# Diagonal and first-level scores by sums of ones, sample values stored as columns, and another order of the opening, in a hybrid decoder step

## The chip, the cores and the metric

The kernel runs on one core of a Trainium2 chip. The metric is the device time of one execution in microseconds, shown as the median of several runs. TensorE (PE) multiplies matrices and accumulates into PSUM; VectorE (DVE) and ScalarE (ACT) work element by element on SBUF and PSUM; GpSimd (POOL) does the same on SBUF; transfers are started by the queues of SyncE (SP) and ACT and carried by 16 DMA engines. The engines run on their own and meet at semaphores.

## The reference

One layer of a decoder for 256 prompt tokens and 8 sample tokens (one new token of each of 8 sequences with carried states). Cut to what the change touches:

```
proj = rms_norm(x) @ w_in                 # columns: retention q,k,v,gate; HGRN2 query,forget,input,gate; merge gates
# retention, per head: S' = gamma*S + k^T v;  o = (q k^T * decay) v + (q*decay) S
# HGRN2, per head, f = forget gate, b = cumsum(log f):
A[n,m] = sum_d q[n,d] * k[m,d] * exp(b[n,d] - b[m,d])     for m <= n
o = A v + (q * exp(b)) S
S' = diag(exp(b_last)) S + (k * exp(b_last - b))^T v
# for a sample token (one step): S' = diag(f) S + k v^T,  o = S'^T q
x = x + merged @ w_out;  x = x + swiglu(rms_norm(x));  y = rms_norm(x)
```

The diagonal of A is A[n,n] = sum_d q[n,d] k[n,d], since the exponential is 1 there. For two neighbours n = m+1 it is sum_d q[n,d] f[n,d] k[m,d].

## The kernel before

Features lie on the partitions, tokens along the free dimension (T = 264: 256 prompt tokens, then 8 sample tokens). Every weight chunk (4 blocks of 128 rows by 256 columns) is loaded by SP into one of four ring slots `raw`, rounded by ACT to `hi` (type fp32r, line 503), and its rest `raw - hi` is written by DVE to `lo` (line 846). PE then makes three products of each block, hi by h_hi, hi by h_lo and lo by h_hi (`use_chunk`, lines 1271 to 1273). A chunk is 24 such matmuls. ACT starts on a chunk when the chunk four places before it has been used.

The first 160 chunks are 8 heads of 20 chunks; head 0 is written out (`first_head` of PE and SP, `head(0, first=True)` of ACT and DVE), heads 1 to 7 are a hardware loop. Between the chunks PE does the small work of attention, `attend(i, h)` with i the chunk in the head (one chunk later in head 0 for stages 13 to 16, by `stage_of`), and in the first chunks of the next head `tail(i, h)`. After that come the merge, `w_out`, and the two feed-forward projections, which the change does not touch. What orders the work is the code of each engine, written by hand, with semaphores between them.

The steps that the change touches, per head:

- Stage 13, PE: keys and values are transposed into token rows (`natural`, line 1298), and the 8 sample columns of the values by `row_of` (line 1303, two transposes). ACT copies the sample rows to `v_row` (line 599) and stores them to DRAM (line 602). Stage 14: ACT reads them back, spread over all partitions, as `v_all` [128, 8 samples, 256] (line 672).
- Stage 15, PE: `row_of` of the HGRN2 input (one transpose), DVE copies it to `hv_row` (line 1071), ACT stores it (line 656) and in stage 16 reads it back as `hv_all` [128, 8, 128] (line 666).
- DVE updates the sample states, S = v_all * k + S, 8 instructions for retention (line 1078) and 8 for HGRN2 (line 1104); each reads the row of one sample, which is contiguous.
- The scores A of 256 tokens in two blocks of 128 are put together from a diagonal and seven levels. POOL (head 0: levels 0 to 3 on POOL, the others on DVE) makes for level n the products `q_lev[n]` and `k_lev[n]` (lines 792 to 822). In stage 16 PE multiplies them (line 1381, seven matmuls) and, for the diagonal, whole 128 by 128 blocks of query and key (line 1375, two matmuls, the second with `hkey_back`, a reversed key that DVE writes at line 949). DVE masks the diagonal out of it (line 1085) and places the levels by predicated copies (line 1097).
- DVE ends the head with `hg_stage` (line 1117); ACT then copies `o_rows` (line 693), which PE transposes in `tail(0, h)` (line 1312) after the first chunk of the next head.

In the opening PE waits for the first 4 tiles of x and of two weight chunks. ACT issues four loads, waits for three small DVE steps, loads its table with an Exp (line 516) and only then rounds x (line 522) and the weights (lines 544, 546); DVE makes the rests (lines 861, 870).

## Time and profile before

| | us |
|---|---|
| median of 3 runs (1743.85 to 1744.68) | 1744.54 |
| the profiled execution | 1744.08 |
| its span, first to last instruction | 1742.1 |
| PE busy | 1726.6 |
| DVE busy | 1064.9 |
| ACT busy | 799.0 |
| POOL busy | 247.3 |
| one head of the loop (heads 1 to 7) | 67.68 |

The span is cut into 40 slices on the profile page; PE is busy by 90% or more in each, at a granted clock of 90% or more in each. The DMA engines are busiest in the first slice (314 GB/s) and move 175 to 257 GB/s in nearly all others. The table is read like this: PE fills the span but for 15.5 us, so time is won only where PE has less to do or waits less; the other engines' busy time counts only where PE waits for it.

### The profile page before, as it was taken

What the parts mean: (1) busy time and instruction counts of PE and PEld (TensorE: products, weight loads), DVE (VectorE), ACT (ScalarE), POOL (GpSimd) and SP (SyncE); (2) the same over time, 40 slices, a digit from 0 to 9 for tenths busy, and PEclk for the clock granted to TensorE, in tenths of its full rate; (3) what the DMA queues carried; (4) which work ended last, traced back from release to release, by engine and by line L of the source; (5) the groups of instructions that cost most, each with busy time, mean ns of one, the idle gap of its engine ahead of it and who ended that gap; (6) DMA issues with size and microseconds to landing.
All of it is one profiled execution on the core that took longest, in us unless ns stands there. A gap on an engine that the chain in (4) does not pass through costs nothing.

```text
span 1742.1 us, 37526 instructions
## 1 busy us (share of the span) xinstructions
PE 1726.6 (99%) x14460; PEld 1712.0 (98%) x14460; DVE 1064.9 (61%) x1267; ACT 799.0 (46%) x995; POOL 247.3 (14%) x344
## 2 busy tenths in 40 slices
PE   9999999999999999999999999999999999999997
PEld 9999999999999999999999999999999999999997
DVE  7867766766766755555566655555555555545444
ACT  7465465565564633444434443444444443333332
POOL 0372461551642000000000000000000000000000
PEclk9999999999999999999999999999999999999999
DMA  9867767777677555555566556655555556555553
GB/s 314 257 214 239 228 206 248 224 226 241 208 232 232 177 186 182 182 181 181 181 209 205 180 180 188 183 182 179 182 181 181 180 180 187 184 184 175 189 182 111
DMA packets 393656, 346.78 MB, mean 199 GB/s; under 512 B 13184, under 2 KB 388864, under 8 KB 392576
## 3 DMA queue, kind: packets, MB, share of 16 engines
q1 hardware_dynamic: 371136, 318.71, 59.6%
q10 hardware_dynamic: 22464, 27.27, 4.4%
q8 instruction: 41, 0.67, 0.2%
q14 instruction: 15, 0.12, 0.0%
HBM read 329.51 MB, written 16.42 MB: 199 GB/s over the span
## 4 chain that ended last, share of the span: by engine, by line
PE 95%; DVE 2%; POOL 1%; DMA 1%; issue 0%; SPq 0%; ACT 0%; DVEq 0%; ACTq 0%
PE pA L1271 15%; PE pA L1273 14%; PE pA L1272 14%; PE pB L1271 13%; PE pB L1273 13%; PE pB L1272 13%; PE p L1271 3%; PE p L1273 3%; PE p L1272 3%; DMA raw<-in_w_in 1%; PE p L1381 1%; PE p L1407 1%; PE p L1298 0%; DVE lo L846 0%; PE p L1356 0%
## 5 line engine op out<-in xcount | busy, mean ns | idle before, releaser
L846 DVE TENSOR_TENSOR lo<-raw,hi 128x1024 fp32r<-128x1024 f32 x564 | 701.5, 1247 | 541.9 <-ACT hi L503 535.8
L503 ACT CAST hi<-raw 128x1024 fp32r<-128x1024 f32 x564 | 590.7, 1048 | 700.4 <-PE pA L1273 322.1
L1271 PE MATMUL pA<-h_hi,hi 128*128 128x264 f32 x1680 | 481.0, 286 | 1.4 <-issue 1.1
L1273 PE MATMUL pA<-h_hi,lo 128*128 128x264 f32 x1680 | 475.5, 283 | 0.0
L1272 PE MATMUL pA<-h_lo,hi 128*128 128x264 f32 x1680 | 475.5, 283 | 0.0
L1271 PE MATMUL pB<-h_hi,hi 128*128 128x264 f32 x1464 | 417.4, 285 | 0.2 <-DVE lo L846 0.2
L1273 PE MATMUL pB<-h_hi,lo 128*128 128x264 f32 x1464 | 414.5, 283 | 0.0
L1272 PE MATMUL pB<-h_lo,hi 128*128 128x264 f32 x1464 | 414.4, 283 | 0.0
L1271 PEld LDWEIGHTS pA<-h_hi,hi 128*128 128x128 f32 x1680 | 315.9, 188 | 7.9 <-issue 6.3
L1272 PEld LDWEIGHTS pA<-h_lo,hi 128*128 128x128 f32 x1680 | 316.0, 188 | 0.0
L1273 PEld LDWEIGHTS pA<-h_hi,lo 128*128 128x128 f32 x1680 | 315.8, 188 | 0.0
L1271 PEld LDWEIGHTS pB<-h_hi,hi 128*128 128x128 f32 x1464 | 275.3, 188 | 0.7 <-DVE lo L846 0.4
L1272 PEld LDWEIGHTS pB<-h_lo,hi 128*128 128x128 f32 x1464 | 275.3, 188 | 0.2
L1273 PEld LDWEIGHTS pB<-h_hi,lo 128*128 128x128 f32 x1464 | 275.2, 188 | 0.0
L832 POOL TENSOR_TENSOR x<-x,vec 128x528 f32<-128x528 f32 x8 | 12.2, 1523 | 1185.3 <-DVE sq L1245 1158.0
L1271 PE MATMUL pB<-hid_hi,hi 128*128 128x264 f32 x352 | 99.8, 284 | 0.0
L1271 PE MATMUL pA<-hid_hi,hi 128*128 128x264 f32 x352 | 99.7, 283 | 0.0
L1273 PE MATMUL pB<-hid_hi,lo 128*128 128x264 f32 x352 | 99.6, 283 | 0.0
L1272 PE MATMUL pB<-hid_lo,hi 128*128 128x264 f32 x352 | 99.6, 283 | 0.0
L1272 PE MATMUL pA<-hid_lo,hi 128*128 128x264 f32 x352 | 99.6, 283 | 0.0
L1273 PE MATMUL pA<-hid_hi,lo 128*128 128x264 f32 x352 | 99.5, 283 | 0.0
L1271 PE MATMUL p<-ro_hi,hi 128*128 128x264 f32 x256 | 72.6, 284 | 0.0
(274 smaller groups left out, 2373.2 us busy)
## 6 DMA issues: line engine op xcount, KB each, us to landing
raw<-in_w_fin SPq DMA_DIRECT2D x176, 512.0 KB, 3.5
raw<-in_w_in SPq DMA_DIRECT2D x128, 512.0 KB, 3.7
raw<-in_w_in SPq DMA_DIRECT2D x188, 256.0 KB, 4.2
raw<-in_w_fout SPq DMA_DIRECT2D x88, 512.0 KB, 3.9
raw<-in_w_ret SPq DMA_DIRECT2D x32, 512.0 KB, 4.3
raw<-in_w_out SPq DMA_DIRECT2D x32, 512.0 KB, 4.5
S_ret<-in_s_ret SPq DMA_DIRECT2D x32, 256.0 KB, 3.8
v_all<-v_rows ACTq DMA_DIRECT2D x8, 1024.0 KB, 6.4
```

Source lines behind the costliest of these rows:

```text
L503: copy(hi[s], raw[s]).then_inc(hi_done, 1)
L832: tt(x2[:, 2 * g:2 * g + 2, :], x2[:, 2 * g:2 * g + 2, :], vec[:, V_FINAL + 2 * g:V_FINAL + 2 * g + 2].rearrange("p (k a) -> p k a", a=1). ...
L846: tt(lo[s], raw[s], hi[s].bitcast(F32), ALU.subtract).then_inc(split_done, 1)
L1271: mm(outs[t][:, ::-1], w_hi, a_hi[:, kt, ::-1], start=(kt == 0), stop=False)
L1272: mm(outs[t][:, ::-1], w_hi, a_lo[:, kt, ::-1], start=False, stop=False)
L1273: last = mm(outs[t][:, ::-1], w_lo, a_hi[:, kt, ::-1], start=False, stop=(kt == CK * n - 1))
L1381: last = mm(p56[:, n // 4, (n % 4) * P:(n % 4) * P + P], k_lev[n][:], q_lev[n][:], start=True, stop=True)
L1407: last = mm(p7[32 * g:32 * g + 32, 0, cols], rows[:, 32 * b:32 * b + 32], state[:, b, :], start=(r == 0), stop=(r == 1), tile_position=(0, ...
```

## The change

It has three parts.

*Scores.* The diagonal is made elementwise: DVE multiplies query by key (256 columns of the new tile `dots`), POOL multiplies `q_lev[0]` by the even keys (128 more columns, in place of the two `k_lev[0]` products). ACT rounds the 384 columns to `dots_hi`, DVE makes the rest `dots_lo`, and PE multiplies both by a matrix of ones in fp32r, which sums over the partitions and gives the sum in every row. The two block matmuls, the matmul of level 0 and `hkey_back` go away. Level 0 is read from `p4` instead of `p56`, and `p4` is given free by the first predicated copy.

*Sample values as columns.* The three `row_of` transposes, the copies `v_row` and `hv_row` go away. ACT stores the sample columns of `vT` and `hig` as they stand, 8 floats of each partition, so the arrays in DRAM hold the samples innermost, and `v_all` and `hv_all` are now [128, 256, 8] and [128, 128, 8]: a row of one sample is read with a step of 8 floats. The store of `vT` is issued in chunk 11 (before: chunk 13), that of `hig` ahead of `hval_back`.

*Opening.* ACT issues two loads instead of four and then loads the table with an Exp of one element; the Exp of the lower bounds comes after the first four tiles. SP takes over the two loads and issues all of them in the order in which they are used.

```diff
@@ first_head of SP
-                load_x_tile(0)
-                load_x_tile(1)
-                for k in range(1, 4):
-                    if k > 1:
-                        load_x_tile(k)
+                for k in range(4):
+                    load_x_tile(k)
+                    if k:
                         sp.dma_start(first_slot(0, k), first_tiles(k, HQ)).then_inc(first_a[k], 16)
                     sp.dma_start(first_slot(1, k), first_tiles(k, RQ)).then_inc(first_b[k], 16)
@@ opening of ACT
             act.dma_start(first_slot(0, 0), first_tiles(0, HQ)).then_inc(first_a[0], 16)
-            act.dma_start(first_slot(1, 0), first_tiles(0, RQ)).then_inc(first_b[0], 16)
-            act.dma_start(first_slot(0, 1), first_tiles(1, HQ)).then_inc(first_a[1], 16)
+            act.wait_ge(setup_done, 1)
+            fn(table_load[:, 0:1], epsilon[:], ACT.Exp)
...
-            act.wait_ge(lb_max, 3)
-            fn(lb_tmp[:, 1:3, :], lb_tmp[:, 1:3, :], ACT.Exp).then_inc(lb_exp, 1)
@@ head of ACT
-                        copy(v_row[0:NS], p56[0:NS, 1, 0:RV]).then_inc(v_row_done, 1)
...
+                    if i == (11 if first else 8):
+                        act.wait_ge(dots_done, h + 1)
+                        act.wait_ge(products, h * steps + 4)
+                        copy(dots_hi[:], dots[:]).then_inc(dots_hi_done, 1)
...
+                    if i == 11:
+                        act.wait_ge(a_free, h * 3 + 3)
+                        act.dma_start(v_dram[bass.ds(h, 1)].rearrange("h a p b -> p (h a) b"), vT[:, :, NP:T]
+                                      ).then_inc(v_row_out, 16)
@@ levels of POOL
+                    if i == 0:
+                        step(tt(dots[:, NP:].rearrange("p (b s) -> p b s", s=1),
+                                q_lev[0][:].rearrange("p (b s) -> p b s", s=1), k0, ALU.mult))
@@ head of DVE
-                ts(hkey_back[:], z_nsig[:, P:NP][:, ::-1], omlb[:, bass.ds(h, 1)], None, ALU.mult).then_inc(hkey_turned, 1)
                 dve.wait_ge(forget_done, h * 3 + 3)
+                tt(dots[:, 0:NP], hquery[:, 0:NP], hkey[:, 0:NP], ALU.mult).then_inc(dots_done, 1)
...
+                    if i == (12 if first else 9):
+                        dve.wait_ge(dots_hi_done, h + 1)
+                        tt(dots_lo[:], dots[:], dots_hi[:].bitcast(F32), ALU.subtract).then_inc(dots_split, 1)
...
-                        nc.vector.tensor_copy(hv_row[0:NS], p7[0:NS, 0, 384:512])
...
-                            last = stt(S_ret[:, b, :], v_all[:, b, :], qk[:, 1, NP + b:NP + b + 1], S_ret[:, b, :],
+                            last = stt(S_ret[:, b, :], v_all[:, :, b], qk[:, 1, NP + b:NP + b + 1], S_ret[:, b, :],
...
-                            last = stt(S_hg[:, b, :], hv_all[:, b, :], hkey[:, NP + b:NP + b + 1], S_hg[:, b, :],
+                            last = stt(S_hg[:, b, :], hv_all[:, :, b], hkey[:, NP + b:NP + b + 1], S_hg[:, b, :],
@@ attend of PE
-                        row_of(p56[0:NS, 1, e * 128:e * 128 + 128], vT[:, e, NP:T])
...
-                    row_of(p7[0:NS, 0, 384:512], hig[:, 0, NP:T]).then_inc(p7_full, 1)
...
-                    for b in range(2):
-                        last = mm(p4[:, 0, b * P:b * P + P], hkey_back[:] if b else hkey[:, 0:P],
-                                  hquery[:, b * P:b * P + P], start=True, stop=True)
-                    last.then_inc(p4_full, 1)
+                    pe.wait_ge(dots_split, h + 1)
+                    mm(p4[:, 0, 0:3 * P], ones_r[:], dots_hi[:], start=True, stop=False)
+                    mm(p4[:, 0, 0:3 * P], ones_r[:], dots_lo[:], start=False, stop=True).then_inc(p4_full, 1)
...
-                    for n in range(NLEV):
+                    for n in range(1, NLEV):
```

PE, stage 16 of head 0, before (`p` stands for the PSUM tiles p4, p56 and p7, `cst` for the identity):

```order
L1298 MATMUL p<-cst,hig 128x128
L1298 MATMUL p<-cst,hval_back 128x128
L1298 MATMUL p<-cst,rg_sig 128x128 x2
L1375 MATMUL p<-hquery,hkey 128x128
L1375 MATMUL p<-hquery,hkey_back 128x128
L1381 MATMUL p<-q_lev,k_lev 128x128 x7
```

And after:

```order
L1308 MATMUL p<-cst,hig 128x128
L1308 MATMUL p<-cst,hval_back 128x128
L1308 MATMUL p<-cst,rg_sig 128x128 x2
L1378 MATMUL p<-dots_hi,ones_r 128x384
L1379 MATMUL p<-dots_lo,ones_r 128x384
L1383 MATMUL p<-q_lev,k_lev 128x128 x6
```

Three matmuls of 128 columns have become two of 384 columns; the three transposes of line 1303, which stood in stages 13 and 15, have no counterpart.

ACT in head 0, chunks 11 to 14, before (the casts of 128x4x256 are the rounding of a chunk):

```order
L503 CAST hi<-raw 128x4x256 x4
L631 ACTIVATE S_ret<-S_ret,cst 128x2048
L503 CAST hi<-raw 128x4x256
L593 ACTIVATE kd_nat<-p,cst 128x128 x2
L599 COPY v_row<-p 8x256
L600 COPY v_nat<-p 128x512
L602 DMA v_rows<-v_row 8x256
```

And after:

```order
L502 CAST hi<-raw 128x4x256 x3
L621 CAST dots_hi<-dots 128x384
L628 DMA v_rows<-vT 128x2x8
L502 CAST hi<-raw 128x4x256
L634 ACTIVATE S_ret<-S_ret,cst 128x2048
L502 CAST hi<-raw 128x4x256
L594 ACTIVATE kd_nat<-p,cst 128x128 x2
L598 COPY v_nat<-p 128x512
```

The rounding of `dots` and the store of the sample values, with its wait for `vT`, now stand two chunks earlier, ahead of the rounding of chunk 16.

ACT in the opening, before:

```order
L506 DMA vec<-in_vectors 128x65
L507 DMA raw<-in_w_in 128x2x128
L508 DMA raw<-in_w_in 128x2x128
L509 DMA raw<-in_w_in 128x2x128
L516 ACT_TABLE_LOAD
L516 ACTIVATE lb_tmp<-lb_tmp 128x16
L522 ACTIVATE h_hi<-x_in,vec 128x264
```

And after:

```order
L505 DMA vec<-in_vectors 128x65
L506 DMA raw<-in_w_in 128x2x128
L508 ACT_TABLE_LOAD
L508 ACTIVATE table_load<-epsilon 128x1
L519 ACTIVATE h_hi<-x_in,vec 128x264
```

Two loads have left the ACT queue ahead of the table load, and with the one-element Exp the table load no longer waits for DVE.

## Rows read from the trace of the kernel before

**Rows 1.** The page: busy time of PE and its weight loads.
```profile
PE 1726.6 (99%) x14460; PEld 1712.0 (98%) x14460; DVE 1064.9 (61%) x1267; ACT 799.0 (46%) x995; POOL 247.3 (14%) x344
```

**Rows 2.** Stretch, us; busy of PE, PEld, DVE, ACT, POOL; clock, DMA share, GB/s.
```profile
0.00:87.61 87.61, 82.75 (x673) 79.32 (x673) 70.08 (x132) 55.87 (x93) 19.10 (x28) 1.00 0.93 284
87.61:155.29 67.68, 67.68 (x582) 66.23 (x581) 46.93 (x68) 37.98 (x59) 30.86 (x44) 1.00 0.75 229
15.00:20.00 5.00, 5.00 (x44) 5.00 (x43) 3.57 (x5) 4.73 (x8) 0.00 (x0) 1.00 1.11 341
```

**Rows 3.** Chain of work in the third head: start us, its us, what.
```profile
187.87 0.11 PE p L1303
...
196.09 0.43 PE p L1361 x2
...
199.96 0.45 PE p L1375 x4
200.41 1.56 PE p L1381 x14
...
202.10 0.12 PE pA L1272
...
216.28 0.33 PE p L1312 x3
```

**Rows 4.** Timeline of DVE, end of the third head: start, us, work, [idle before].
```profile
198.65 3.26 DVE L1078 SCALAR_TENSOR_TENSOR S_ret<-v_all,qk,S_ret 128x256 f32<-128x256 f32 x8 [1.03 <-DMA v_all<-v_rows]
...
207.44 2.18 DVE L1104 SCALAR_TENSOR_TENSOR S_hg<-hv_all,hkey,S_hg 128x128 f32<-128x128 f32 x8
...
210.90 0.71 DVE L1015 TENSOR_TENSOR rg_gate<-pA,rms_inv 128x528 f32<-128x528 f32 x1
211.98 1.23 DVE L846 TENSOR_TENSOR lo<-raw,hi 128x1024 fp32r<-128x1024 f32 x1 [0.37 <-ACT hi L503]
...
214.14 0.35 DVE L1117 SCALAR_TENSOR_TENSOR hg_stage<-hg_mid,run_f,pB 128x128 f32<-128x128 f32 x1
```

**Rows 5.** Timeline of ACT in the third head (ACTq: its DMA issues).
```profile
189.16 0.31 ACTq L602 DMA_DIRECT2D v_rows<-v_row  x1
...
192.02 0.43 ACTq L672 DMA_DIRECT2D v_all<-v_rows  x1
...
215.04 0.48 ACT L693 COPY o_rows<-p 128x384 f32<-128x384 f32 x1 [2.29 <-DVE hg_stage L1117]
```

**Rows 6.** Duration of one instruction of three DVE lines, ns least/median/most.
```profile
L1097 DVE COPY_PREDICATED hg_scores<-cst,p x56: 297/306/455, 70.6 to 544.4; 128x128 f32<-128x128 int32 x56
...
L925 DVE COPY oT<-p x8: 167/168/169, 83.1 to 557.0; 128x16 f32<-128x16 f32 x8
...
L927 DVE COPY ohT<-p x8: 155/156/158, 83.2 to 557.1; 128x8 f32<-128x8 f32 x8
```

**Rows 7.** Timeline of the opening, ACT and PE.
```profile
3.03 1.28 ACT L516 ACT_TABLE_LOAD   x1 [3.03 <-issue]
...
15.27 1.05 ACT L503 CAST hi<-raw 128x1024 fp32r<-128x1024 f32 x1 [0.27 <-issue]
...
5.96 0.36 PE L1416 MATMUL pA<-h_hi,hi 128*128 128x264 f32 x1 [1.31 <-DVE lo L870]
...
21.43 0.39 PE L1271 MATMUL pA<-h_hi,hi 128*128 128x264 f32 x1 [0.29 <-DVE h_lo L861]
```

**Rows 8.** Timeline of the end of head 0, POOL, DVE and PE.
```profile
42.36 0.35 POOL L809 TENSOR_TENSOR k_lev<-hkey,run_g 128x64 f32<-128x64 f32 x1
...
43.10 1.39 POOL L812 TENSOR_TENSOR run_g<-run_g,run_f 128x128 f32<-128x128 f32 x1
...
59.56 0.29 DVE L975 TENSOR_TENSOR q_lev<-hquery,run_f 128x128 f32<-128x128 f32 x1 [0.82 <-POOL run_f L813]
...
65.19 0.27 DVE L1071 COPY hv_row<-p 8x128 f32<-8x128 f32 x1
...
80.70 0.54 PE L1312 MATMUL p<-cst,o_rows 128*128 128x128 f32 x3 [0.16 <-ACT o_rows L693]
```

More of the change, by code:

```diff
@@ L163, in build @@
         hkey = alloc(heads, "hkey", [P, T])
-        hkey_back = alloc(heads, "hkey_back", [P, P])
+        dots = alloc(heads, "dots", [P, 3 * P])
+        dots_lo = alloc(heads, "dots_lo", [P, 3 * P], F32R)
+        dots_hi = alloc(heads, "dots_hi", [P, 3 * P], F32R)
         hval_back = alloc(heads, "hval_back", [P, P])
@@ L175, in build @@
         v_nat = alloc(heads, "v_nat", [P, 2, RV])
[L176 to L178 removed]
+        hv_all = alloc(heads, "hv_all", [P, HV, NS])
         kd_nat = alloc(heads, "kd_nat", [P, 2, DK])
@@ L192, in build @@
         S_hg = alloc(heads, "S_hg", [P, NS, HV])
-        k_lev = [alloc(heads, f"k_lev{i}", [P, P]) for i in range(NLEV)]
+        k_lev = [None] + [alloc(heads, f"k_lev{i}", [P, P]) for i in range(1, NLEV)]
         run_f = alloc(heads, "run_f", [P, NP])
@@ L1299, in natural @@
                 return last
-            def row_of(out, samples):
-                return transpose(out, samples, c_ident)
             def tail(i, h):
```

73 lines of the change are left out of this document (35 added, 38 removed).

## Prediction

> **What bounds the kernel now.** I read the busy times of the page first: PE is busy for 1726.6 us of the 1742.1 us span, no other engine for more than 61% [rows 1]. Then the stretches: a loop head lasts 67.68 us and PE is busy for all 67.68 of it, while DVE is busy for 46.93, ACT for 37.98 and POOL for 30.86; head 0 with the opening lasts 87.61 us with 82.75 busy [rows 2]. So in heads 1 to 7 a matmul less is time less, as long as nobody else becomes late, and in head 0 it depends on who ends the waits. The chain of waits gives the price of one PE step without the overlap of the pipeline, so I take PE's prices from it [rows 3]. The timelines of DVE, ACT and PE at a head's end show how much room the other engines have [rows 3 to 5], and those of the opening and of the end of head 0 who waits for whom there [rows 7, 8].
>
> **PE's work per head.** Out go three transposes of line 1303 at 0.11 us, 0.33; the two block matmuls of line 1375, four records in 0.45; and one of the seven level matmuls, 2 of the 14 records of line 1381, 1.56 * 2/14 = 0.22 [rows 3]. Together 1.00 us. In come two matmuls of 384 columns. The trace has none of that width. The operands are fp32r, and the nearest row is line 1272, 264 fp32r columns in 0.12 us; by columns that is 0.12 * 384/264 = 0.175 each, 0.35 for both. The other bound is the fp32 row, line 1361, 256 columns in 0.43, which would make 0.65 each and 1.29 for both [rows 3]. I take 0.35, the row of the same type. Net 0.65 us less per head, 0.43 of it (0.11 + 0.45 + 0.22 - 0.35) after stage 14; by the other bound a head has 0.29 us more work than before.
>
> **Steps that others get or lose.** ACT gets `dots_hi` (384 columns; the copy of 384 in line 693 took 0.48 [rows 5]) and loses `v_row`; DVE gets a product of 256 and a difference of 384 columns (each below the 0.71 of 528 columns in line 1015 [rows 4]) and loses `hkey_back` and `hv_row` (0.27 [rows 8]). In the loop they stand at chunks 3 to 9 of a head, seven chunks before PE asks for `dots_split`, and DVE is idle 20.8 us and ACT 29.7 us of each head [rows 2], so I cost them at nothing; without that cover they would cost at most 0.48 + 2 * 0.71 = 1.9 us a head. POOL swaps two products of 64 columns for one of 128, done long before PE's stage 16 in the loop.
>
> The new wait of ACT for `vT` in chunk 11 has the rounding of chunk 16 queued behind it, and behind that DVE's `lo` and SP's next load. In the loop `vT` is written while ACT rounds chunk 15, so it costs nothing. In head 0 DVE is behind its chunks and ACT will stand there for a few us, so that chunks 16 and 17 are rounded later; PE reaches a chunk about four chunks after the ring is filled, 96 matmuls of 0.12 or 11.5 us [rows 3], and does not see it. The store of the samples becomes 256 pieces of 32 bytes in place of 8 rows; its price is not in the trace. Before it was issued at 189.16 and the reading back at 192.02, which leaves 2.9 us [rows 5]; now it is issued two chunks earlier, 48 matmuls of 0.12 or 5.8 us [rows 3], so it may last three times as long before `v_all` is late. The `v_all` issue itself waits for stage 14 as before; DVE waits 1.03 us for the landing [rows 4], and that stays.
>
> **The strided reads.** The 16 state updates now read every eighth float. Their number of elements per head is 8 * 256 + 8 * 128 = 3072. Contiguous they take 1.05 ns an element: the eight of line 1078 take 1.08 us more than the eight of line 1104 for 1024 elements more [rows 4]. No row shows DVE reading SBUF with this step. Bounds: nothing from below (fewer bytes are not read, so no gain). From above, line 1097 writes into runs of 1, 2, 4 and more floats, otherwise the same 128 columns, and takes 455 ns at most against 306 in the middle [rows 6], 1.16 ns an element, taken as the price of the shortest runs: x = 3.6 us a head. Between them, lines 925 and 927 read PSUM with a step of 32 floats: 16 elements 168 ns, 8 elements 156 [rows 6], 1.5 ns for one more, 0.45 above the contiguous price: x = 1.4 us.
>
> What x costs: DVE's chain from 198.65 to the end of `hg_stage` at 214.49 has two gaps, 0.37 before 211.98 and about 0.14 before 210.90, both waits for PE's chunk, which now comes 0.43 earlier, so only 0.1 is left. Behind it `o_rows` ends at 215.52 and PE takes it at 216.28 [rows 3 to 5], 0.76 of room. So 0.8 us of x a head is free, and what is beyond stalls PE one for one.
>
> I take x at 0, or anywhere below 0.8. Line 1097 is a masked write, not a read, and its middle value shows that jumps between runs of four floats and more cost nothing; 12 ns between lines 925 and 927 may as well be a second run of the output. It is the weakest step. On this step two pages of the Trainium skill pull in opposite directions. The Trainium skill's page Advanced Engine Details and Errata, section SBUF Cachelines, says that SBUF has lines of 16 bytes and that an access pattern with a new line at every access is penalised; at 32 bytes a step that is the third rival below. The Trainium skill's page VectorE: DVE Perf Modes, section Mode 1× (REGULAR), says that the baseline mode assumes nothing, odd strides included, and gives one result per cycle; that is my x = 0. No row here shows which of the two holds.
>
> **Opening.** ACT loads its table at 3.03 and PE starts at 5.96 [rows 7]. Two DMA issues fewer and no wait for DVE may bring that forward by up to 1 us. I count nothing of it: PE stands again at 21.43 for `h_lo` [rows 7], made by an ACT that is busy 4.73 of the 5 us before, and ACT itself had waited at 15.27 for chunk 4 while the DMA engines were full (share 1.11, 341 GB/s) [rows 2, 7]. The bytes ahead of chunk 4 are the same, so PE only waits longer at 21.43. Bounds: 0.5 us later (SP now issues 11 small loads before the first big one) and 0.5 earlier.
>
> **Head 0.** From 59.56 on it runs at DVE's pace: DVE waits 0.82 us for POOL, and PE waits for `o_rows` at 80.70 [rows 8]. PE's own 0.65 is therefore not won here. `hv_row` takes 0.27 off DVE's chain; POOL's level 0 may take from 0.4 less to 0.7 more, since its two products took 0.74 together and one of 128 columns 1.39 at its slowest [rows 8]. I take 0 for both, with 0.7 either way.
>
> **Sum.** 7 * 0.65 = 4.55 us less: 1744.08 (the profiled execution, span plus 1.98) - 4.55 = 1739.5; the median of the runs shown is 0.46 above that execution, so 1740.0. As a function of the strided price: 1740.0 + 7 * max(0, x - 0.8) + x, the last x because head 0 has no room.
>
> **Rivals.** (1) Everything as forecast, but head 0 and the opening give their share too: 0.65 + 0.5 less, 1738.9. Against it stands PE's wait at 80.70; it lies inside my own range. (2) A small price of strides eats the gain: with x = 1.4 the formula gives 1740.0 + 4.2 + 1.4 = 1745.6. For it: lines 925 and 927. (3) DVE takes the place of PE: each strided element costs one cycle more or so (1.05 to 1.16 ns, line 1097), x = 3.2 to 3.6, 1760 to 1763. It ends slower than before from x = 1.3 on, 0.41 ns an element. Place: lines 1078 and 1104; then `hg_stage` and `o_rows` are late and PE stands at the head of each head. (4) The wide matmuls run at the fp32 price: 7 * 0.29 = 2.0 more than before, 1746.5; the fp32r rows speak against it. That the change does not do what it says is true of the opening in my forecast already.
>
> **How the numbers follow.** A measurement of this kernel can tell about 0.2%, 3.5 us, from no change. Forecast with rival 1: 0.55, 1738.3 to 1741. Rival 2, with values on both sides of the time before: 0.20, 1741 to 1749. Rival 3: 0.22, 1749 to 1764. Rival 4: 0.03. Range 1738.3 to 1753: it leaves out the upper 0.17 of rival 3 and 0.02 below. The forecast's own range is 1738.3 to 1741. Faster by over 0.2% (below 1741.0): 0.55 and a little of rival 2, 0.56. Within: 0.19. Slower (above 1748.0): 0.25.
>
> **What the profile would show.** Right: loop heads of 67.03 us with PE still busy throughout, two records of about 0.17 at the ones matmuls, lines of the state updates at 3.3 and 2.2 us for eight, PE starting before 5.5 and standing longer at about 21. Wrong: state updates of 4.5 us or more for eight, a PE wait for `o_rows` in every head (rivals 2, 3); ones matmuls of 0.6 (4); a longer wait of DVE for `v_all` (the store of 32-byte pieces).

## The result, and the profile after

The kernel got slower: 1753.73 us (median of 6 runs, 1751.8 to 1754.51) against 1744.61 before, ratio 1.005 with the interval [1.004, 1.006]. The forecast was 1740.0, its range ended at 1753.0. The profiled execution of after took 1751.8 us, span 1750.0; it is the fastest of the six, 1.9 below their median, so that its trace shows 7.9 of the 9.1 us.

The busy times of the page of after, against [rows 1]: PE has fewer instructions and is busy for 2.4 us less, in a span that is 7.9 us longer.

```profile
PE 1724.2 (99%) x14404; PEld 1708.6 (98%) x14404; DVE 1087.5 (62%) x1268; ACT 801.3 (46%) x996; POOL 256.2 (15%) x336
```

Where the 7.9 us are is told by one PE line that every loop head has at its start, the head sums of the squared outputs (line 1320 before, 1326 after). Its row gives, after the durations, the start of its first and its last record. First before, then after:

```profile
L1320 PE MATMUL p<-o_sq,head_mean x32: 386/412/437, 86.9 to 561.0; 128*64 128x264 f32 x32
```

```profile
L1326 PE MATMUL p<-o_sq,head_mean x32: 386/412/437, 90.7 to 568.8; 128*64 128x264 f32 x32
```

The opening with head 0 became 3.8 us longer (86.9 to 90.7); the seven loop heads lasted 474.1 and now 478.1, 4.0 longer; what follows is the same (1181.1 and 1181.2; the last of the 40 slices of before lies there, in which PE is busy by 70 to 80% and not by 90% as in the others). The forecast had the loop heads 4.55 shorter. The opening with head 0, then the first loop head in the view of stretches, to be held against [rows 2]:

```profile
0.00:91.40 91.40, 82.88 (x666) 79.38 (x666) 73.82 (x133) 56.33 (x94) 18.26 (x27) 1.00 0.89 272
91.40:159.80 68.40, 67.25 (x573) 65.69 (x573) 49.76 (x68) 38.13 (x59) 32.24 (x43) 1.00 0.75 224
```

PE is busy for 67.25 us in this head, but the head takes 68.40: for the first time PE stands in a loop head, for 1.15 us. The waits of PE say for whom (line, tile, engine it waited for; us in total, times, longest):

```profile
PE pA L1281 <- DVE rg_gate L1023: 4.5, 6, 1.1
PE p L1318 <- ACT o_rows L696: 2.1, 8, 0.3
PE p L1418 <- DVE lo L877: 2.1, 1, 2.1
PE p L1409 <- DVE S_hg L1114: 1.7, 1, 1.7
```

Rows one and two are the loop heads (and once, 0.2 us, head 0), row three the opening, row four head 0. DVE at the end of the third head, to be held against [rows 4]:

```profile
202.07 4.94 DVE L1086 SCALAR_TENSOR_TENSOR S_ret<-v_all,qk,S_ret 128x256 f32<-128x256 f32 x8
...
212.54 2.99 DVE L1114 SCALAR_TENSOR_TENSOR S_hg<-hv_all,hkey,S_hg 128x128 f32<-128x128 f32 x8
...
216.55 0.73 DVE L1023 TENSOR_TENSOR rg_gate<-pA,rms_inv 128x528 f32<-128x528 f32 x1
217.17 1.24 DVE L851 TENSOR_TENSOR lo<-raw,hi 128x1024 fp32r<-128x1024 f32 x1
...
219.33 0.37 DVE L1127 SCALAR_TENSOR_TENSOR hg_stage<-hg_mid,run_f,pB 128x128 f32<-128x128 f32 x1
```

The state updates that read every eighth float take 4.94 us for eight where they took 3.26, and 2.99 where they took 2.18: 2.49 us more a head. That is the x of the prediction, 0.81 ns for each of the 3072 elements. DVE has no gap left from there to `hg_stage`, and `rg_gate`, which frees `pair_a` for the next head's first chunk, is late.

How late depends on when `v_all` lands. In the third head DVE did not wait for it; in the fourth it waited for 1.00 us, in the sixth not at all. The state updates of these two heads, each with PE's line at the start of the next head:

```profile
270.85 4.90 DVE L1086 SCALAR_TENSOR_TENSOR S_ret<-v_all,qk,S_ret 128x256 f32<-128x256 f32 x8 [1.00 <-DMA v_all<-v_rows]
295.81 0.67 PE L1326 MATMUL p<-o_sq,head_mean 128*64 128x264 f32 x4
407.19 4.90 DVE L1086 SCALAR_TENSOR_TENSOR S_ret<-v_all,qk,S_ret 128x256 f32<-128x256 f32 x8
432.19 0.67 PE L1326 MATMUL p<-o_sq,head_mean 128*64 128x264 f32 x4
```

Between the two rows lie 24.96 and 25.00 us, and 24.9 to 25.0 in each of the seven loop heads, while the heads themselves take from 67.68 to 68.71. In before every loop head takes 67.68, whenever its updates begin. So in after the loop heads run at DVE's pace from the state updates on, and DVE's wait for `v_all` (3.7 us in all, 5.4 in before), which cost nothing before, now counts in full.

PE's new matmuls in the same head (start, duration with the pipeline):

```profile
203.99 0.42 PE L1378 MATMUL p<-dots_hi,ones_r 128*128 128x384 f32 x1
204.25 0.34 PE L1379 MATMUL p<-dots_lo,ones_r 128*128 128x384 f32 x1
204.42 1.50 PE L1383 MATMUL p<-q_lev,k_lev 128*128 128x128 f32 x12
```

From start to start they take 0.26 and 0.17 us, 0.43 for both where 0.35 was forecast and 1.29 was the bound of fp32.

In head 0 DVE works without a gap from the last levels to `hg_stage`. Its rows, against [rows 8]:

```profile
61.13 0.28 DVE L983 TENSOR_TENSOR q_lev<-hquery,run_f 128x128 f32<-128x128 f32 x1
...
67.08 4.93 DVE L1086 SCALAR_TENSOR_TENSOR S_ret<-v_all,qk,S_ret 128x256 f32<-128x256 f32 x8
...
77.50 2.92 DVE L1114 SCALAR_TENSOR_TENSOR S_hg<-hv_all,hkey,S_hg 128x128 f32<-128x128 f32 x8
```

and one of ACT and one of PE there:

```profile
52.18 1.05 ACT L502 CAST hi<-raw 128x1024 fp32r<-128x1024 f32 x1 [4.61 <-DVE vT L1007]
...
84.48 0.54 PE L1318 MATMUL p<-cst,o_rows 128*128 128x128 f32 x3 [0.16 <-ACT o_rows L696]
```

ACT stands for `vT` as forecast, 4.61 us. The last levels begin at 61.13 in place of 59.56, 1.57 later, and PE takes `o_rows` at 84.48 in place of 80.70, 3.78 later: 2.2 us are added between the two. Most of the 1.57 is there early: `rms_inv` is made at 36.18, and before at 34.81, 1.37 later.

### The profile page after: what moved, and what is told of

The parts are those of the page before. It is cut to its first block, busy times and chain, and to the rows that moved or that the text cites. A ratio compares the mean times of both kernels' runs of the same rounds, so it can differ in the third digit from the quotient of the medians.

```text
span 1750.0 us, 37423 instructions
## 1 busy us (share of the span) xinstructions
PE 1724.2 (99%) x14404; PEld 1708.6 (98%) x14404; DVE 1087.5 (62%) x1268; ACT 801.3 (46%) x996; POOL 256.2 (15%) x336
## 4 chain that ended last, share of the span: by engine, by line
PE 67%; DVE 1%; issue 0%; DVEq 0%; ACT 0%; ACTq 0%
PE pB L1281 10%; PE pB L1283 10%; PE pA L1281 10%; PE pB L1282 10%; PE pA L1283 10%; PE pA L1282 10%; PE p L1281 3%; PE p L1283 3%; PE p L1282 3%; DVE x L1264 0%; DVE S_hg L1114 0%; DVE hg_scores L1105 0%; DVE rms_inv L911 0%; DVE lo L851 0%; PE p L1560 0%
```

## The experiments

The theory after this reading: the strided reads cost 2.5 us a head, part of that is free and the rest stalls PE; the opening loses about 1.2 us because one queue issues nearly all of its loads. The table holds all runs. The loop heads are the difference of the two starts of that PE line in each kernel; a single trace of the opening moves by up to 1.2 us (the last levels of head 0 begin at 61.13 in after and at 62.36 in e13, which has the same opening), and where the loop heads run at DVE's pace, they move with the landing of `v_all`, by 2 us between e7 and e8, whose loops are the same.

| run | us, median | ratio to before, interval | first, last start | loop heads |
|---|---|---|---|---|
| before | 1744.61 | | 86.9, 561.0 | 474.1 |
| after | 1753.73 | 1.005 [1.004, 1.006] | 90.7, 568.8 | 478.1 |
| e1 scores alone | 1742.35 | 0.9987 [0.9978, 0.9996] | 87.7, 559.5 | 471.8 |
| e2 columns alone | 1753.2 | 1.0053 [1.0039, 1.0067] | 89.4, 570.0 | 480.6 |
| e3 opening alone | 1745.38 | 1.0007 [0.9998, 1.0016] | 88.1, 562.2 | 474.1 |
| e4 early table alone | 1744.52 | 1.0001 [0.9991, 1.001] | 86.8, 560.8 | 474.0 |
| e5 steps 1 to 8 | 1747.12 (one run) | | 88.9, 564.0 | 475.1 |
| e6 pieces of 4 bytes | 1837.44 | 1.0539 [1.0521, 1.0556] | 104.6, 653.1 | 548.5 |
| e7 after, DVE's order | 1745.26 | 1.0004 [0.9995, 1.0014] | 89.6, 563.2 | 473.6 |
| e8 the same, two queues | 1743.44 | 0.9993 [0.9984, 1.0003] | 89.1, 560.7 | 471.6 |
| e9 scores, order, two queues | 1741.03 | 0.998 [0.9971, 0.9989] | 86.7, 558.5 | 471.8 |
| e10 hv as columns | 1744.42 | 0.9999 [0.999, 1.0008] | 88.2, 561.5 | 473.3 |
| e11 v as columns | 1747.38 | 1.0016 [1.0007, 1.0025] | 88.2, 564.1 | 475.9 |
| e12 e9 with hv as columns | 1741.09 | 0.998 [0.997, 0.9989] | 87.2, 558.3 | 471.1 |
| e13 after, read contiguously | 1741.16 | 0.9981 [0.9972, 0.999] | 89.6, 559.1 | 469.5 |
| e14 the same, two queues | 1739.93 | 0.9974 [0.9964, 0.9984] | 87.2, 556.7 | 469.5 |

**The three parts apart.** e1 puts the scores part alone on the kernel before; its core is

```diff
-                    for b in range(2):
-                        last = mm(p4[:, 0, b * P:b * P + P], hkey_back[:] if b else hkey[:, 0:P],
-                                  hquery[:, b * P:b * P + P], start=True, stop=True)
-                    last.then_inc(p4_full, 1)
+                    pe.wait_ge(dots_split, h + 1)
+                    mm(p4[:, 0, 0:3 * P], ones_r[:], dots_hi[:], start=True, stop=False)
+                    mm(p4[:, 0, 0:3 * P], ones_r[:], dots_lo[:], start=False, stop=True).then_inc(p4_full, 1)
```

> The kernel before with the scores part alone: dots, ones matmuls and six level matmuls; samples as rows, state updates contiguous, opening as before. Out go two block matmuls (0.45 us) and one level matmul (0.22), in come two ones matmuls, which the run of after has at 0.17 to 0.26 us apart; so PE has 0.2 to 0.3 us less per head. Theory (the reads with a step of 32 bytes make DVE late, nothing else does): with them gone the whole gain stays in the seven loop heads, 1.4 to 2.3 us less, ratio 0.9987 to 0.9992, the state updates back at 3.3 and 2.2 us for eight, and no wait of PE for rg_gate. Rival (the wait for dots in DVE and ACT, not the strides, makes rg_gate late): PE waits about 1 us for rg_gate in each loop head as in after, and the time is 4 to 6 us above before.

Measured 2.2 us below before, loop heads 2.3 shorter, 0.33 each, and no wait of PE in them. The scores part does what it was counted for, and its new waits are not the loss.

e2 puts the columns part alone there:

```diff
-                            last = stt(S_ret[:, b, :], v_all[:, b, :], qk[:, 1, NP + b:NP + b + 1], S_ret[:, b, :],
+                            last = stt(S_ret[:, b, :], v_all[:, :, b], qk[:, 1, NP + b:NP + b + 1], S_ret[:, b, :],
...
-                        row_of(p56[0:NS, 1, e * 128:e * 128 + 128], vT[:, e, NP:T])
```

> The kernel before with the columns part alone: three transposes of PE less (0.33 us a head), samples stored and read as columns, 16 state updates with a step of 32 bytes. Theory (the strided reads cost about 2.5 us a head, 0.8 of it free, and DVE then sets a head's pace, so that PE's smaller gain changes nothing): DVE's own chain is that of after, so a loop head lasts as in after, 0.57 us more than before, 4.0 us in seven; head 0 pays about 2.4 more: 6 to 7 us above before, ratio 1.0035 to 1.004, with a PE wait for rg_gate of about 0.8 to 0.9 us in each loop head. Rival (the scores' new work on DVE, ACT and POOL is part of the lateness): less than 3 us above before, and little or no wait for rg_gate.

Measured 8.6 us above before, where 6 to 7 were expected. The first start is 2.5 later, as expected. The loop heads pay 6.5, 2.5 more than in after. The theory that DVE sets a head's pace and PE's gain is lost in it holds all the same: from the state updates to the next head's start e2 takes 24.9 to 25.0 us, as after does with 0.3 us less work for PE. What differs is when the updates begin in a head, 0.40 us later here on average (DVE waits for `v_all` for 5.9 us, 3.7 in after); why, the traces do not show. The medians say the same: after is 0.5 above e2 with an opening that costs 0.8 in e3, so beside the columns the scores are worth little (0.3 us) and not the 2.2 of e1. Measured by PE's own work, the stall is 6.5/7 + 0.33 = 1.26 a head here and 4.0/7 + 0.65 = 1.22 in the trace of after. The waits of PE in this run:

```profile
PE pA L1264 <- DVE rg_gate L1011: 4.8, 7, 0.9
```

e3 is the opening alone:

```diff
-                load_x_tile(0)
-                load_x_tile(1)
-                for k in range(1, 4):
-                    if k > 1:
-                        load_x_tile(k)
+                for k in range(4):
+                    load_x_tile(k)
+                    if k:
                         sp.dma_start(first_slot(0, k), first_tiles(k, HQ)).then_inc(first_a[k], 16)
...
-            act.dma_start(first_slot(1, 0), first_tiles(0, RQ)).then_inc(first_b[0], 16)
-            act.dma_start(first_slot(0, 1), first_tiles(1, HQ)).then_inc(first_a[1], 16)
+            act.wait_ge(setup_done, 1)
+            fn(table_load[:, 0:1], epsilon[:], ACT.Exp)
```

> The kernel before with the opening part alone: early table load, the first small loads all but one of the weights on SP's queue. Theory (one queue issues a load of 128 KB about every 0.5 us, the DMA engines are then at 0.82 to 0.88 instead of 1.0, chunk 2 comes back 2 us later): PE starts 1.3 us earlier, waits 2 us for lo at chunk 2, and everything behind is 1.0 to 1.5 us later, ratio 1.0006 to 1.0009. Rival (the bytes ahead of chunk 4 are the same, so PE waits for chunk 4 as before; the lateness seen in after comes from head 0): within 0.5 us of before, rms_inv and hquery at the times of before.

and e4 is its early table load alone, with the issues of ACT and SP as before:

```diff
             act.dma_start(first_slot(0, 1), first_tiles(1, HQ)).then_inc(first_a[1], 16)
+            act.wait_ge(setup_done, 1)
+            fn(table_load[:, 0:1], epsilon[:], ACT.Exp)
...
-            act.wait_ge(lb_max, 3)
-            fn(lb_tmp[:, 1:3, :], lb_tmp[:, 1:3, :], ACT.Exp).then_inc(lb_exp, 1)
```

> The kernel before with the early table load alone, the loads on two queues as before. Theory (of the opening part only the single queue costs time, and PE stands again for chunk 4 whatever it does before): PE starts about 0.35 us earlier than before, chunk 2 is rounded at about 10.3 us as before, and the time is within 0.5 us of before, so 0.7 to 1.5 us below the run with the whole opening part. Rival (the real Exp, moved behind the first four tiles, is what delays chunk 2 and DVE): chunk 2 rounded at 12 us or later and the time 1.0 to 1.5 us above before, as with the whole opening part.

e3 is 0.8 us above before, with an interval that still holds no change, and 1.2 later at the first start in the trace, where `rms_inv` comes at 35.90 (before 34.81). e4 is where before is, with `rms_inv` at 34.53: neither the early table nor the moved Exp does anything for the end. What differs is who issues. Some rows of SP's queue in after (start, duration of the issue):

```profile
4.85 0.47 SPq L375 DMA_DIRECT2D x_in<-in_xT  x1
5.36 0.43 SPq L415 DMA_DIRECT2D raw<-in_w_in  x1
5.83 0.47 SPq L416 DMA_DIRECT2D raw<-in_w_in  x1
6.35 0.47 SPq L380 DMA_DIRECT2D raw<-in_w_in  x1
```

A load every 0.5 us, so chunk 2 (line 380) is issued at 6.35; before at 5.33. The DMA engines then run below what they did. The same three stretches (the last two columns are their share and GB/s), after and then before:

```profile
4.00:6.00 2.00, 2.00 (x13) 2.00 (x13) 1.39 (x4) 1.20 (x4) 0.00 (x0) 1.00 0.82 233
6.00:8.00 2.00, 1.93 (x16) 1.74 (x15) 1.31 (x4) 1.56 (x5) 0.00 (x0) 1.00 0.88 255
8.00:10.00 2.00, 2.00 (x17) 1.82 (x17) 1.58 (x4) 1.50 (x5) 0.00 (x0) 1.00 0.87 260
```

```profile
4.00:6.00 2.00, 0.69 (x6) 0.53 (x5) 0.83 (x2) 1.46 (x5) 0.00 (x0) 1.00 1.07 307
6.00:8.00 2.00, 1.90 (x14) 1.72 (x15) 1.71 (x5) 1.83 (x6) 0.00 (x0) 1.00 1.01 296
8.00:10.00 2.00, 2.00 (x18) 2.00 (x18) 2.00 (x6) 1.52 (x5) 0.00 (x0) 1.00 1.04 323
```

Some 360 KB less arrive in these six microseconds ((74 + 41 + 63) GB/s for 2 us each). ACT rounds chunk 2 at 12.36 after 2.23 us of waiting for it (before at 10.37), and PE, which started at 4.66 in place of 5.96, stands for 2.12 us until 13.75:

```profile
12.36 0.62 ACT L533 CAST hi<-raw 128x512 fp32r<-128x512 f32 x1 [2.23 <-DMA raw<-in_w_in]
```

**The price of a step.** e5 gives each of the 16 updates a line and a pattern of its own:

```diff
-                        for b in range(NS):
-                            last = stt(S_ret[:, b, :], v_all[:, b, :], qk[:, 1, NP + b:NP + b + 1], S_ret[:, b, :],
-                                       ALU.mult, ALU.add)
+                        va = v_all[:].rearrange("p b e -> p (b e)")
...
+                        stt(S_ret[:, 1, :], va[:, 0:512:2], kb[1], S_ret[:, 1, :], ALU.mult, ALU.add)
+                        stt(S_ret[:, 2, :], va[:, 0:768:3], kb[2], S_ret[:, 2, :], ALU.mult, ALU.add)
```

> The kernel before, with the 16 state updates on lines of their own: the eight of 256 elements read the row of values with steps of 1, 2, 3, 4, 5, 6, 7 and 8 floats, the eight of 128 elements with steps of 1, 2, 4 and 8 floats, in runs of two floats every 64 bytes, in runs of four floats every 128 bytes, then with the second input instead at a step of 8 floats, then with both inputs at it. So the sample states are not the kernel's; only the times of these lines are wanted. Known: 0.48 us at step 1 and 0.69 at step 8 for 256 elements. Theory A (the price is for opening another 16-byte piece of SBUF at an access, so it follows the share of accesses that do so, 1/4, 1/2, 3/4, 1 and then 1): 0.48, 0.55, 0.62, 0.69 and from there flat to step 8; runs of two 0.07 of 0.11 less than step 8, runs of four as contiguous. Theory B (the price grows with the bytes passed over): even steps of 0.03, so 0.51 at step 2, 0.57 at step 4, 0.69 at step 8. Theory C (free up to a bound, then at once): 0.48 up to some step between 2 and 7, 0.69 behind it. Both inputs strided: 0.45 us if the price is paid once, 0.56 if for each input.

Duration of one instruction (ns least/median/most), lines 1079 to 1086 for steps of 1 to 8 floats, 256 elements:

```profile
L1079 DVE SCALAR_TENSOR_TENSOR S_ret<-v_all,qk,S_ret x8: 464/484/485, 66.1 to 539.7; 128x256 f32<-128x256 f32 x8
L1080 DVE SCALAR_TENSOR_TENSOR S_ret<-v_all,qk,S_ret x8: 467/479/481, 66.5 to 540.2; 128x256 f32<-128x256 f32 x8
L1081 DVE SCALAR_TENSOR_TENSOR S_ret<-v_all,qk,S_ret x8: 550/566/576, 66.9 to 540.5; 128x256 f32<-128x256 f32 x8
L1082 DVE SCALAR_TENSOR_TENSOR S_ret<-v_all,qk,S_ret x8: 679/692/700, 67.4 to 541.0; 128x256 f32<-128x256 f32 x8
...
L1086 DVE SCALAR_TENSOR_TENSOR S_ret<-v_all,qk,S_ret x8: 678/688/736, 69.8 to 543.4; 128x256 f32<-128x256 f32 x8
```

and for 128 elements a step of 4 (1116), runs of two floats every 64 bytes (1118), the second input at a step of 8 (1122), and both (1123); the contiguous one took 346:

```profile
L1116 DVE SCALAR_TENSOR_TENSOR S_hg<-hv_all,hkey,S_hg x8: 445/450/459, 76.5 to 550.1; 128x128 f32<-128x128 f32 x8
...
L1118 DVE SCALAR_TENSOR_TENSOR S_hg<-hv_all,hkey,S_hg x8: 335/342/351, 77.2 to 550.9; 128x128 f32<-128x128 f32 x8
...
L1122 DVE SCALAR_TENSOR_TENSOR S_hg<-hv_all,hkey x8: 441/457/462, 77.8 to 551.4; 128x128 f32<-128x128 f32 x8
L1123 DVE SCALAR_TENSOR_TENSOR S_hg<-hv_all,hkey x8: 441/450/470, 78.1 to 551.8; 128x128 f32<-128x128 f32 x8
```

Free at a step of 2, 0.4 of the full price at 3, all of it from 4 on, and flat. Runs of two floats 64 bytes apart and of four 128 bytes apart (345) are free. Theory A had the right variable (how often an access opens a new 16-byte piece) and the wrong curve; B and C fall. One reading fits these rows: an element takes 1.05 ns, a new piece 1.86 (1.05 + 0.81), and the slower of the two counts. At step 2 half a piece an element, 0.93, is hidden; at step 3, 0.75 * 1.86 = 1.40, which is 0.35 ns or 89 ns for 256 elements above contiguous, measured 82. A second strided input costs nothing more. This is the Trainium skill's page Advanced Engine Details and Errata, section SBUF Cachelines: lines of 16 bytes, and at least two hits on a line are needed for full speed. The rows agree with both sentences. The prediction quoted the penalty and left out the two hits. The other page that it weighed, the Trainium skill's VectorE: DVE Perf Modes, section Mode 1× (REGULAR), with one result per cycle and odd strides included, does not hold here for single floats three or more apart.

Line 1097 [rows 6] does not follow these prices. Its first three instructions in the third head of before write runs of one, two and four floats, and there runs of two cost as much as runs of one:

```profile
203.53 0.46 DVE L1097 COPY_PREDICATED hg_scores<-cst,p 128x128 f32<-128x128 int32 x1 [0.15 <-DVE hg_scores L1085]
204.06 0.45 DVE L1097 COPY_PREDICATED hg_scores<-cst,p 128x128 f32<-128x128 int32 x1
204.58 0.30 DVE L1097 COPY_PREDICATED hg_scores<-cst,p 128x128 f32<-128x128 int32 x1
```

**Is the stride the whole loss?** e6 was to take it away by storing the columns into rows:

```diff
-                        act.dma_start(v_dram[bass.ds(h, 1)].rearrange("h a p b -> p (h a) b"), vT[:, :, NP:T]
-                                      ).then_inc(v_row_out, 16)
+                        for a in range(2):
+                            act.dma_start(v_dram[bass.ds(h, 1), :, a * P:a * P + P].rearrange("h b p -> p (h b)"),
+                                          vT[:, a, NP:T], allow_slow_non_contiguous=True).then_inc(v_row_out, 16)
```

> The kernel after, with the samples' columns stored into rows of DRAM in pieces of 4 bytes (2048 and 1024 a head, in place of 256 and 128 of 32 bytes), so that the reading back and the 16 state updates are contiguous again. Theory (the strided reads are the whole loss of the loop heads and most of that of head 0): updates back at 3.3 and 2.2 us for eight, no wait of PE for rg_gate, each loop head 0.65 us shorter than before instead of 0.57 longer; 8 to 11 us below after, that is 1743 to 1745, what is left above 1740 being the opening's 1.2 and some of head 0. Rival (small pieces are the price of columns, in whatever way they are read): the store, 4 us in pieces of 32 bytes and with 9 us of room before the reading back is issued, does not land in time; DVE waits for v_all for more than the 0.5 us a head of after, and the time is that of after or above it.

It is 93 us above before and 84 above after, a cost of its own. From issue to landing the `hv` store took 14.6 us in pieces of 4 bytes and 5.0 in pieces of 32; ACT waits for that landing with the rounding queued behind, and weights came late too (waits of ACT):

```profile
ACT hi L502 <- DMA hv_rows<-hig: 64.7, 6, 11.5
...
ACT hi L502 <- DMA raw<-in_w_in: 50.7, 17, 8.6
```

The granted clock fell too (from 400 to 650 us PE is busy for 227.8 us at a mean of 0.92; in after it is 1.00 in the loop), so the 84 us are not the transfers alone. So e6 says nothing on the stride. e13 does: after, with every transfer kept, and only the reads contiguous:

```diff
-                            last = stt(S_ret[:, b, :], v_all[:, :, b], qk[:, 1, NP + b:NP + b + 1], S_ret[:, b, :],
+                            last = stt(S_ret[:, b, :], va[:, b * RV:b * RV + RV], qk[:, 1, NP + b:NP + b + 1], S_ret[:, b, :],
```

> The kernel after, in which the 16 state updates read the tiles of sample values contiguously, each a stretch of 256 or 128 floats, and not every eighth; the stores, the transfers and all the rest stay. So the sample states are not the kernel's; only the time is wanted. Theory (the strided reads alone are the loss of the loop heads, and 2.2 us of head 0's): updates back at 3.3 and 2.2 us for eight, no wait of PE for rg_gate, a loop head 0.65 us shorter than before (4.55 in seven), the opening's 1.2 us still there: 1741 to 1742, that is 11.5 to 13 us below after. Rival (the store in pieces of 32 bytes, or the wait for the scores' dots, has a part in the loss): 1743 to 1750.

12.6 us below after. The loop heads last 469.5, 4.6 less than before and 8.6 less than after, and no wait for `rg_gate` is left; each takes 67.04 us, whenever its updates begin. The stores in small pieces, the scores' waits and ACT's 4.61 us for `vT` in head 0 have no part in the loop's loss, and DVE's wait for `v_all` (5.6 us here) costs nothing without the strides. The two traces show 11.0 of the 12.6 us, 8.6 in the loop heads and 2.4 in head 0; the rest is in no trace.

The opening of e13's trace is 1.2 us later than after's. PE stands there for 2.52 us, and then the granted clock (the value ahead of the DMA share) falls to 0.64 and 0.51:

```profile
14.22 0.39 PE L1420 MATMUL p<-h_hi,hi 128*128 128x264 f32 x1 [2.52 <-DVE lo L877]
14.00:16.00 2.00, 1.78 (x9) 1.78 (x10) 1.52 (x4) 1.40 (x3) 0.00 (x0) 0.64 1.13 333
16.00:18.00 2.00, 2.00 (x11) 2.00 (x10) 2.00 (x5) 1.76 (x5) 0.00 (x0) 0.51 1.09 299
```

From 14.57 to 17.86 PE's matmuls start every 0.22 us in place of 0.12, which is the clock's level of 1.2 GHz in place of 2.4; for the 15 of them that is 1.5 us.

e14 is e13 with the changes of e4 in place of those of e3:

> The run before it with the opening's loads on two queues as in the kernel before (early table load kept). It has what the prediction took for granted: strided reads at no price and an opening that costs nothing. Theory (the rest of the sum, 0.65 us of PE's work in seven heads, was right, and head 0 gains nothing): 1739.5 to 1740.5, 1.0 to 1.5 us below the run before it. Rival (head 0 takes up what the opening gives, or PE's gain in the loop is met by a new wait): within 0.4 us of the run before it, or above 1741.5.

1739.93 us, 1.2 below e13, with loop heads of 67.04 us (67.03 forecast): the number forecast, for the kernel that the prediction had in mind.

**How much lateness is free, and where it stalls.** e10 and e11 turn the two sample rows into columns one at a time; the diff of e10, and e11 does the same with `v`:

```diff
-                            last = stt(S_hg[:, b, :], hv_all[:, b, :], hkey[:, NP + b:NP + b + 1], S_hg[:, b, :],
+                            last = stt(S_hg[:, b, :], hv_all[:, :, b], hkey[:, NP + b:NP + b + 1], S_hg[:, b, :],
...
-                    row_of(p7[0:NS, 0, 384:512], hig[:, 0, NP:T]).then_inc(p7_full, 1)
```

> The kernel before with only the 128-wide samples (hv) as columns: one transpose of PE and the copy of hv_row less a head, strided reads in the eight updates of S_hg alone, 0.81 us a head more. Theory (about 1.25 us of DVE's lateness a head is free, as 2.5 us cost 1.25 with the whole columns part): no wait of PE for rg_gate, a loop head 0.11 us shorter, head 0 up to 0.8 longer less 0.27: within 0.8 us of before. Rival A (lateness counts one for one): 0.7 us a loop head more, 5 to 6 us above before. Rival B (the two strided groups cost by their place, and the later one all of it): 1.25 us a loop head, 6 to 9 us above before.

> The kernel before with only the 256-wide samples (v) as columns: two transposes of PE and the copy of v_row less a head, strided reads in the eight updates of S_ret alone, 1.68 us a head more. Theory (1.25 us free): a PE wait for rg_gate of 0.4 us a head, a loop head 0.2 us longer than before, head 0 up to 1.7 longer: 2.0 to 3.5 us above before. Rival A (one for one): 1.46 us a loop head, 10 us or more above before. Rival B (only the place counts, and the earlier group costs nothing since DVE waits for v_all anyway): 0.2 us a loop head less, 0 to 1 us below before.

Loop heads 0.11 us shorter for x = 0.8 (no stall), 0.26 longer for x = 1.6 (a stall of 0.26 + 0.22 = 0.48), and 0.93 longer for x = 2.4 in e2 (1.26); the x are the totals of the two lines against before, by heads. So some 1.15 us of lateness are free on average over the heads (1.63 - 0.48 in e11, 2.40 - 1.26 in e2) and the rest counts one for one, wherever the strided reads stand. e10 and e11 came out at the times expected, 0.1 us below and 2.8 above before; but PE stands in e11 for `o_rows` (1.0 us in five loop heads) and only once, for 0.2 us, for `rg_gate`, where 0.4 a head were expected.

e7 leaves the strides in and takes the low parts of a head's last two chunks out of DVE's way:

```diff
-                    split_lo(4 + i, c + (4 + i), 1)
+                    if i < 18:
+                        split_lo(4 + i, c + (4 + i), 1)
...
                         stt(hg_gate[:], hig[:, 1, :], vec[:, V_HG:V_HG + 1], hg_sig[:], ALU.mult, ALU.mult)
+                        split_lo(22, c + 22, 1)
...
                             ).then_inc(hg_end_done, 1)
+                        split_lo(23, c + 23, 1)
```

> The kernel after, with the low parts of the last two chunks of a head (1.2 us each) put behind rg_gate, and the last of them behind hg_stage, in DVE's order; the strided reads stay. Theory (DVE is late only on the chain from v_all to rg_gate and hg_stage at a head's end, and has room behind it): PE's waits for rg_gate (4.5 us in all) and o_rows (2.1) go, a loop head is 0.5 to 0.65 us shorter than before, the state updates still at 4.9 and 3.0 us; 7 to 9 us below after, 1744.5 to 1747. Rival (what is late is DVE's work as a whole, or PE wants those low parts, or their raw slots come free too late for the loads): the wait moves to lo or to the loads, and the time is within 3 us of after.

8.5 us below after (of which the traces show 4.5 in the loop heads and 1.1 ahead of them). The wait for `rg_gate` is gone, with the updates as slow as in after (693 and 443 ns on average). From the state updates to the next head's start it is now 23.7 to 23.9 us in place of 25.0: one low part of 1.2 us less stands ahead of `rg_gate` and of `hg_stage`. Not all came back: the loop heads are 0.5 us shorter than before, not the 3.5 to 4.6 expected. A head is still 0.6 us longer than in e13. Its updates begin 0.5 us later than in the trace of after (DVE waits for `v_all` for 7.3 us), so strides, DVE's order and the landing of `v_all` make the stall together. PE still stands for `o_rows`, in head 0 and in six loop heads:

```profile
PE p L1321 <- ACT o_rows L696: 1.8, 7, 0.3
```

e8 is e7 with the changes of e4 in place of those of e3:

> As the run before it (the scores, the columns, DVE's order changed), with the opening's loads on two queues as in the kernel before and the early table load kept. Theory (the single queue costs 1.2 us whatever comes later): 1.0 to 1.5 us below the run before it. Rival (head 0 runs at DVE's pace and takes up what the opening gains): the same time within 0.4 us.

1.8 us lower, but that does not price the queue: the first start is 0.5 earlier, and the loop heads, with the same code as in e7, are 2.0 shorter. Their updates begin 0.37 us earlier in a head on average (DVE waits for `v_all` for 4.8 us, 7.3 in e7), and from there it is 23.7 to 23.9 us in both, but for one head of e8 in which PE does not stand.

**A version that beats both.** e9 is e1 with the changes of e4 and e7, e12 is e9 with that of e10:

> The kernel before with the scores part, DVE's changed order at a head's end, and the early table load with two queues; samples as rows, no strided reads. Theory (the scores alone are worth 2.2 us, loop heads without strided reads have no stall for the order to remove, head 0 runs at DVE's pace and gains the 1.1 us that the order gave it beside the strided reads): 2.2 to 3.3 us below before, 1741.3 to 1742.4. Rival (the order, not the strides, was worth the 8.5 us, because PE lost time there in before too): 5 us or more below before.

> The first kernel of this call (scores, order, two queues) with the 128-wide samples as columns as in the second. Theory (0.81 us of strided reads lie in DVE's free room, PE has one transpose less): a loop head 0.11 us shorter, 0.8 us in seven; head 0 up to 0.5 longer: 0 to 0.8 us below the first kernel of this call. Rival (with PE's 0.3 us of scores gone, the room is used up): 1 to 5 us above it, with a PE wait for rg_gate or o_rows in every head.

e9 runs in 1741.03 us, 3.5 below before (a little more than expected) and 12.7 below after. Its loop heads are those of e1 (471.8), as the theory has it: without strided reads the order has no stall to remove. e12 gains 0.7 in the loop and loses 0.5 ahead of it, 1741.09, which is no gain where up to 0.8 was expected: hv as columns is worth nothing in the end.

## Why the prediction was wrong

**PE's work per head: right.** Forecast 0.65 us less, 0.32 of it by the scores. The loop heads of e13 are 4.6/7 = 0.66 shorter, those of e1 0.33. Rival 4 is out: the wide fp32r matmuls cost 0.43 for both, a little above the 0.35 by columns and far from the 1.29 of fp32.

**The strided reads: the step that failed.** "I take x at 0, or anywhere below 0.8." x is 2.5 us a head, 0.81 ns an element, between the two other prices that the prediction had (0.45 and 1.16 ns). The reason given, that line 1097's middle value shows jumps between runs of four and more to cost nothing, was true and did not bear on the case: single floats 32 bytes apart do cost, as e5 has it. The nearest sign was line 1097's slowest value, of runs of one and two, which the prediction set aside as a masked write; it is not the same price, since reads in runs of two are free. Rival 3 is what happened, at 0.81 ns and not a cycle's 1.05.

**The room on DVE: right in kind, its size not fixed.** 0.8 us a head was counted as free. Without the scores some 1.15 are (e2, e11), in the trace of after 1.26 ((478.1 - 469.5)/7 = 1.23 of stall for x = 2.49). The prediction had 0.37 + 0.14 of gaps and 0.76 before `o_rows`, 1.27 in all, and took off 0.43 because PE's chunk would come earlier with the scores. That deduction is not refuted: in after the updates happen to begin 0.40 us earlier in a head than in e2. Had they begun as in e2, 43.68 us after a head's start, a head of after would take 43.68 + 24.99 = 68.67 us, a stall of 1.63 against e13's 67.04, and 0.86 us of x would be free; that is an estimate from the two traces. What the sum had wrong is "DVE waits 1.03 us for the landing [rows 4], and that stays": the wait goes from none to 1.0 us from head to head, and counts once DVE is late. In after PE waits longest for `rg_gate`, a place that the sum did not look at; with less lateness, in e11, it is `o_rows`, as the sum had it.

**The function of x: it gives the time for the right x.** 1740.0 + 7 * 1.7 + 2.5 = 1754.4 with x = 2.5, and 1753.73 was measured; at x = 0 it gives 1740.0, and e14 took 1739.93. The first agreement is partly luck: the loop heads should have cost 7.4 us more than before by it (7 * (1.7 - 0.65)) and cost 4.0 in the trace, while opening and head 0 cost 3.8 where it had 2.5; and the trace has 7.9 of the 9.1 us.

**Opening: wrong by about 1 us.** It cost 0.8 by the median of e3, 1.2 by its trace and by e14 against e13. "The bytes ahead of chunk 4 are the same, so PE only waits longer at 21.43" took the DMA engines to be full from the start. From 4 to 10 us they are full when two queues issue (1.01 to 1.07, e4 as before) and not when one issues nearly all (0.82 to 0.88 in after, 0.83 to 0.89 in e3). The bound of 0.5 us later was too narrow. That the early table load gives nothing (e4) was right.

**Head 0: as forecast.** It has no room. From the first of its last levels to the first start, which leaves the opening out, it is 27.39 us before, 27.93 in e10, 28.98 in e11 and 29.53 in e2: 0.54, 1.59 and 2.14 more for an x of 0.80, 1.63 and 2.40, that is x itself, less the 0.27 of `hv_row` where that goes. After has 29.60 and e13 27.22, 2.38 apart for x = 2.49. At the first start only 1.1 of it shows, because e13's opening is 1.2 later, in which PE stood longer for chunk 2 (2.5 us, after 2.1) and lost 1.5 us by the clock. PE's 0.65 is not won here, as forecast: 27.22 against 27.39 is less than `hv_row`.

**Steps that others get: right at nothing in the loop.** The run that has them all without the stride, e13, shows PE's whole gain. The store in pieces of 32 bytes takes 4.0 us to land and has 9 (issued at 187.41 in the third head, read back at 196.41); DVE waits for `v_all` for 3.7 us in all of after, before 5.4, and the updates begin 42.7 to 43.8 us after a head's start, before 43.6 to 44.0.

## What to carry to other kernels

Price a new access pattern by how many elements it takes from each 16-byte piece of SBUF before it leaves it, and measure it, before trading engine work for it: here three transposes of 0.11 us were traded for 2.5 us of DVE. An engine that is busy for 62% can still have a stretch with no gap at a loop's end, and what is queued there that nobody wants yet (the low parts of chunks that PE reaches two and three chunks of 2.9 us later) is the first thing to move. Where an engine has room, a transfer that lands now earlier and now later costs nothing; once a change has used the room up, that spread is in the time, so compare traces by the step that sets the pace, and not by their sums alone. At the start of a kernel count issues per queue, not bytes alone: a queue that takes 0.5 us an issue does not fill the DMA engines with loads of 128 KB.

## What the runs showed of the hardware that was not expected

- VectorE reading fp32 from SBUF: steps of 1 and 2 floats 484 and 479 ns for 256 elements, 3 floats 566, 4 to 8 floats 679 to 694 on average; runs of two floats every 64 bytes and of four every 128 as contiguous (342 and 345 against 346 for 128 elements); two strided inputs 450 to 457 whether one or both. The rule "the slower of 1.05 ns an element and 1.86 ns a 16-byte piece" is worked out from these rows, not seen in itself.
- A store from SBUF to DRAM in pieces of 4 bytes: 14.6 us to land where the same bytes in pieces of 32 bytes took 5.0, with weight loads on the other queue late beside it.
- SP issues a load every 0.5 us (0.43 to 0.47 each and a gap); one queue of 128 KB loads kept the DMA engines at 0.82 to 0.88, two at 1.01 to 1.07.
- TensorE's granted clock fell to 0.64 and 0.51 in two stretches of 2 us after PE had stood for 2.52 us in e13's opening; matmuls of 264 fp32r columns then started every 0.22 us in place of 0.12, for 3.3 us.
- A masked copy of 128 elements into runs of one, two and four floats took 0.46, 0.45 and 0.30 us, where reads in runs of two cost nothing.
